# GpSimd adds the halo mask of the first tile to the bias tile; TensorE's one-row mask products go

## What was changed

The mask value (0 or -30000) becomes a column of the constants. For t = 1 GpSimd adds it in place to 128 columns of the head's bias tile before each step: first columns 0 to 127, then, once VectorE has read the tile, columns 128 to 255, and so on. The query blocks of t = 1 are taken from last to first, as the last block sees the fewest halo keys. Each of the 64 steps of VectorE in t = 1 waits for its GpSimd addition instead of for the bias transfer. The row of ones, the mask row and its two transfers are gone.

```diff
-def step_of(i):
-    return 2 * (i // 8) + i % 2, i % 8 // 2
+def step_of(t, i):
+    qb = i % 8 // 2
+    return 2 * (i // 8) + i % 2, NB - 1 - qb if t == 1 else qb
...
         def scores(item):
...
-                w.wait_ge(self.mask_in, "mask")
-                w.wait_ge(self.set_done, "ones2")
...
-                    masked = old and t == 1
-                    ins = e.matmul(out[:, lo:hi], lhsT=self.QT[...], rhs=rhs, start=True, stop=not masked)
-                    if masked:
-                        ins = e.matmul(out[:, lo:hi], lhsT=self.ones2[r0:r0 + 1, :], rhs=self.mrow[r0:r0 + 1, 0:hi - lo], start=False, stop=True)
+                    ins = e.matmul(out[:, lo:hi], lhsT=self.QT[...], rhs=rhs, start=True, stop=True)
...
         def top(item):
...
-            w.wait_ge(self.bias_in[s], (t, h))
+            if t == 1:
+                w.wait_ge(self.bias_masked, i)
+            else:
+                w.wait_ge(self.bias_in[s], (t, h))
...
+        def mask_bias(i):
+            h, place = 2 * (i // 8) + i % 2, i % 8 // 2
+            s = (NH + h) % NBIAS
+            if place:
+                w.wait_ge(self.z_done, (1, i - 2))
+            else:
+                w.wait_ge(self.bias_in[s], (1, h))
+            part = self.bias[:, s, place * 128:place * 128 + 128]
+            e.tensor_scalar(out=part, in0=part, scalar1=self.hmask_sb, scalar2=None, op0=ALU.add).then_inc(
+                self.bias_masked.sem, self.bias_masked.add(i))
...
+        for i in range(64):
+            work.append((AT[("soft", 1, i - 2)] if i >= 2 else AT[("q", 1, 0)], 3, i, mask_bias, i))
```

More of the change, by code:

```diff
@@ L539, in declare @@
         self.bias_t = self.dram_in("bias_t", [NH, 128, 640])
-        self.hmask = self.dram_in("hmask", [2, 512], BF16)
         self.out = nc.dram_tensor("out", [N_OUT, D], F32, kind="ExternalOutput").ap()
@@ L591, in declare @@
         self.cmask_sb = small[:, 256:257]
+        self.hmask_sb = small[:, 257:258]
         self.gcol = sb("gcol", [128, 4, KC], F32)
@@ L600, in declare @@
         self.hpre = sb("hpre", [128, KC, 2], BF16)
-        self.mrow = sb("mrow", [128, 512], BF16)
-        self.ones2 = sb("ones2", [128, 128], BF16)
         self.ps = nc.alloc_psum_tensor("ps", [128, 8, 512], F32)
@@ L609, in signals @@
         self.consts = c("consts", 16)
-        self.mask_in = c("mask_in", 16)
         self.xpre_in = c("xpre_in", 16)
@@ L650, in signals @@
         self.z_done = c("z_done")
+        self.bias_masked = c("bias_masked")
         self.PT_done = c("PT_done")
@@ L862, in scores @@
             if i0 == 0:
-                w.wait_ge(self.mask_in, "mask")
-                w.wait_ge(self.set_done, "ones2")
                 w.wait_ge(self.kq_done, ("q", t, KC - 1))
-            qb = step_of(i0)[1]
+            qb = step_of(t, i0)[1]
             q0 = qb * 128
@@ L877, in scores @@
                     rhs = self.KT[r0:r0 + 64, fc, (t - 1) % 2 if old else t % 2, k0:k0 + hi - lo]
-                    masked = old and t == 1
-                    ins = e.matmul(out[:, lo:hi], lhsT=self.QT[r0:r0 + 64, fc, q0:q0 + 128], rhs=rhs, start=True, stop=not masked)
-                    if masked:
-                        ins = e.matmul(out[:, lo:hi], lhsT=self.ones2[r0:r0 + 1, :], rhs=self.mrow[r0:r0 + 1, 0:hi - lo], start=False, stop=True)
+                    ins = e.matmul(out[:, lo:hi], lhsT=self.QT[r0:r0 + 64, fc, q0:q0 + 128], rhs=rhs, start=True, stop=True)
                 if (h2, c0) == (0, 512):
@@ L895, in values @@
             _, t, i = item
-            h, qb = step_of(i)
+            h, qb = step_of(t, i)
             if i % 8 == 0:
@@ L1421, in pool_program @@
         e.memset(self.tres[:], 0.0).then_inc(self.set_done.sem, self.set_done.add("tres"))
-        e.memset(self.ones2[:], 1.0).then_inc(self.set_done.sem, self.set_done.add("ones2"))
         w.wait_ge(self.set_done, "half")
@@ L1511, in load_bias @@
             e.dma_start(out=self.bias[:, s, :], in_=self.bias_t[h]).then_inc(self.bias_in[s].sem, self.bias_in[s].add((t, h)))
-        def mask_rows():
-            e.dma_start(out=self.mrow[0:1, :], in_=self.hmask[0:1, :]).then_inc(self.mask_in.sem, self.mask_in.add("mask"))
-            e.dma_start(out=self.mrow[64:65, :], in_=self.hmask[1:2, :]).then_inc(self.mask_in.sem, self.mask_in.add("mask"))
         e.dma_start(out=self.small_sb, in_=self.small).then_inc(self.consts.sem, self.consts.add("all"))
@@ L1542, in sp_program @@
                 work.append((i, 5, NH * t + h, load_bias, (t, h)))
-        work.append((AT[("ada", 1, 0, 0)], 7, 0, mask_rows, ()))
         for _, _, _, run, args in sorted(work, key=lambda x: x[:3]):
@@ L1625, in _common_inputs @@
     f = np.float32
-    hm = np.zeros((2, 512), dtype=ml_dtypes.bfloat16)
-    if seq_start:
-        hm[:] = NEG
     small = np.zeros((128, 272), dtype=f)
@@ L1635, in _common_inputs @@
     small[:, 256] = 0.0 if seq_start else 1.0
+    small[:, 257] = NEG if seq_start else 0.0
     return {
@@ L1640, in _common_inputs @@
         "bias_t": _bias_tile(attn_rel_bias[0]),
-        "hmask": hm,
     }
```

## The program it belongs to

```python
kb = lax.dynamic_slice_in_dim(k_pad, n * CHUNK, BAND, axis=1)
vb = lax.dynamic_slice_in_dim(v_pad, n * CHUNK, BAND, axis=1)
scores = jnp.einsum("bqhd,bkhd->bhqk", qc, kb).astype(jnp.float32) + bias[None]
valid = key_slot >= (LEFT_CHUNKS - n) * CHUNK
scores = jnp.where(valid[None, None, None, :], scores, NEG_INF)
p = jax.nn.softmax(scores, axis=-1).astype(vb.dtype)
return jnp.einsum("bhqk,bkhd->bqhd", p, vb)
```

## The kernel as it stood

| what | value |
|---|---|
| time, median of 3 executions | 1943.41 us (1939.66 to 1944.47) |
| span of the profiled execution, slowest core (core 1) | 1939.9 us (other cores from 1926.9 us) |
| TensorE matmul busy | 1848.2 us, 95% |
| VectorE / ScalarE / GpSimd busy | 980.7 (51%) / 798.3 (41%) / 197.3 us (10%) |
| one-row mask products (L881) | 88 matmuls, starts 908.8 to 1107.8 us, busy 23.84 us |
| their shapes | 48 of 128 columns, 16 of 256, 16 of 384, 8 of 512 |
| VectorE bias and bound (L1270) | 256 instructions of 817 ns, 209.0 us |
| GpSimd instruction on 128x1 (L1414) | 303 ns |

### Its profile

One profiled execution on the slowest core, in us unless ns is written; L12 is line 12 of the kernel. 1 busy time (PEld: TensorE's weight loads), 2 busy tenths in 40 slices (PEclk: granted clock), 3 DMA queues, 4 the chain that ended last, 5 costly groups with the idle time before them and its releaser, 6 DMA issues. The chain is left out here.

```text
span 1939.9 us, 30547 instructions; the slowest of 8 cores (1926.9 to 1939.9 us)
## 1 busy us (share of the span) xinstructions
PE 1848.2 (95%) x12240; PEld 932.9 (48%) x12240; DVE 980.7 (51%) x1908; ACT 798.3 (41%) x1551; POOL 197.3 (10%) x410
## 2 busy tenths in 40 slices
PE   2999999989999999999999979999999999999998
PEld 1554444434444444444554535555455554554443
DVE  0566656423333334322664525765477547885532
ACT  3544554322322223243454433655546535544311
POOL 2001112101111010011010110000200002000100
PEclk8999999989999999999999989999999999999999
DMA  9958989956777776369799999524674447542851
GB/s 178 187 148 175 227 191 197 213 117 136 119 135 140 122 160 188 87 207 169 138 160 147 174 252 264 193 104 138 235 255 174 136 153 254 184 139 103 269 193 60
DMA packets 85493, 330.86 MB, mean 171 GB/s; under 512 B 7652, under 2 KB 7782, under 8 KB 69480
## 3 DMA queue, kind: packets, MB, share of 16 engines
q1 hardware_dynamic: 53720, 235.05, 36.8%
q0 software_dynamic: 31632, 93.85, 32.8%
HBM read 384.98 MB, written 63.44 MB: 231 GB/s over the span
## 5 line engine op out<-in xcount | busy, mean ns | idle before, releaser
L803 PE MATMUL ps<-hT,slot 128*128 128x512 bf16 x4512 | 1019.5, 381 | 11.2 <-DMA slot<-wunits 6.0
L803 PEld LDWEIGHTS ps<-hT,slot 128*128 128x128 bf16 x4512 | 426.0, 98 | 500.7 <-issue 7.8
L836 PE MATMUL ps<-slot,act 128*128 128x512 bf16 x1840 | 417.7, 382 | 4.8 <-DVE tres L1240 3.3
L1053 ACT ACTIVATE P<-z,stats 128x640 bf16<-128x640 f32 x256 | 212.1, 828 | 336.6 <-DVE stats L1270 269.4
L836 PEld LDWEIGHTS ps<-slot,act 128*128 128x128 bf16 x1840 | 175.3, 98 | 206.5 <-issue 5.0
L1240 DVE TENSOR_TENSOR tres<-ps,G 128x512 f32<-128x512 f32 x144 | 99.3, 691 | 285.8 <-ACT junk L1025 252.4
L1035 ACT ACTIVATE th<-ps 128x512 f32<-128x512 f32 x198 | 116.6, 589 | 298.4 <-PE ps L803 298.3
L1193 DVE SCALAR_TENSOR_TENSOR th<-th,ps 128x512 f32<-128x512 f32 x198 | 135.8, 686 | 191.0 <-ACT th L1035 190.3
L1270 DVE CUSTOM_DVE_ANT_0 z<-ps,bias 128x640 f32<-128x640 f32 x256 | 209.0, 817 | 29.1 <-PE ps L881 20.5
L1025 ACT ACTIVATE junk<-ps 128x512 bf16<-128x512 f32 x144 | 85.8, 596 | 243.1 <-PE ps L836 240.7
L1278 DVE COPY PT<-ps 128x640 bf16<-128x640 bf16 x256 | 124.5, 486 | 114.0 <-PE ps L891 113.4
(11 more groups left out here) (83 smaller groups left out, 1144.6 us busy)
## 6 DMA issues: line engine op xcount, KB each, us to landing
slot<-wbf SPq DMA_DIRECT2D x96, 1024.0 KB, 7.7
x<-x SPq DMA_DIRECT2D x139, 512.0 KB, 6.5
slot<-wunits POOLq DMA_DIRECT2D x28, 1024.0 KB, 19.5
wbf<-wlater POOLq DMA_DIRECT2D x23, 1024.0 KB, 16.3
bias<-bias_t SPq DMA_DIRECT2D x64, 320.0 KB, 5.4
slot<-wlater POOLq DMA_DIRECT2D x16, 1024.0 KB, 28.0
x<-xa SPq DMA_DIRECT2D x28, 512.0 KB, 12.1
x<-wunits POOLq DMA_DIRECT2D x24, 512.0 KB, 7.8
```

The costliest lines, as they stand in the source:

```text
L803: ins = e.matmul(ps[:, bank, :], lhsT=W[:, kc, c0:c0 + 128], rhs=hT[:, kc, :], start=(kc == 0), stop=(kc == KC - 1))
L836: ins = e.matmul(ps[:, bank, :], lhsT=lhsT, rhs=W[:, j - j0, :], start=(j == 0), stop=(j == last - 1))
L1053: e.activation(out=self.P[:, i % 3, :], in_=self.z[:, i % 2, :], func=AF.Exp, bias=self.st(96 + i % 3), scale=-1.0, accum_out=self.st(104 ...
```

## Measured

Change in run time: -0.48%.

| | before | after |
|---|---|---|
| time, median of 4 executions each | 1942.18 us (1939.66 to 1944.47) | 1931.97 us (1930.80 to 1933.09) |
| ratio, 95% interval | | 0.9952 (0.9937 to 0.9966) |
| span of the profiled execution (its time) | 1939.9 us | 1929.5 us (1931.25 us) |
| TensorE matmul busy | 1848.2 us, 95% | 1821.8 us, 94% |
| GpSimd busy | 197.3 us, 10% | 236.2 us, 12% |

The change is faster by 10.2 us, about 0.5%. A score group is here all the products of one query block for two heads, from the first one's start to the start of what follows. In the last row a step's time is the start of VectorE's bias instruction. Of the runs further down, executions with one die at a much lower clock are left out; their medians are of the others.

What follows compares the result with a forecast made beforehand. The prediction took TensorE to bound tile 1's attention, with DMA full from 1000 us on. Mask products of 18 us, taken as 15 us saved, less what returns as waits for weights, left 10 us: 1933 us, range 1925 to 1942 us.

Steps and rivals of the forecast that it cites:

- TensorE sets the pace in the attention of tile 1: Attention of tile 1, 908.8 to 1107.8 us: TensorE busy 49.97 and 48.71 of 50 us, so removed work comes straight off.
- The products cost 18 us by their starts: 88 mask products in tile 1's attention: 0.16 to 0.32 us each by columns, 18 us summed, 15 us taken as saved.
- a switch of weights that might stay: Part of each mask product's start-to-start step, which may stay with the score products; hence 15 us instead of 18.
- GpSimd's addition takes 0.4 to 0.8 us: 64 additions of 128x128 in tile 1's attention, 25 to 50 us on nearly idle GpSimd, each ending well before needed.
- its way to a slower kernel: Additions hold up weight transfers and row statistics in GpSimd's queue: saving lost plus 7 us, 1950 us; slower given 0.07.
- The transfers give back what is saved behind 1000 us: DMA engines full from 1000 us on: about half the saving largely becomes a longer wait for weights, 10 us remain.
- the wait of 7.9 us: TensorE's single wait for weights after 1000 us in the kernel before, expected to lengthen as products go.
- 1933 us: Whole kernel: forecast time after 10 us saved at the end; chance 0.72 for faster by over 0.3%.

## Review

### Why the prediction came out as it did

**The main cause.** The change made the kernel 10.2 us faster (1942.18 to 1931.97 us, ratio 0.9952, 0.9937 to 0.9966) because 88 one-row products left TensorE in a stretch that it paces: its score groups there fell from 38.7 to 14.3 us. With these products left out alone, and nothing in their place, the kernel took 0.9951 of before, the same. It is only 10 us because the DMA engines, and not TensorE, then set the pace: with six transfers of 1 MB moved out of the stretch in both kernels, the change is worth 18.3 us (1931.5 to 1913.2 us). The time from the first step of tile 1 to the first step of tile 2 puts the causes apart:

| us, median of 8 cores | transfers as before | six of them early |
|---|---|---|
| before | 269.2 | 253.8 |
| products left out alone | 262.5 | 230.0 |
| the change | 262.1 | 235.9 |

Point by point:

- *TensorE sets the pace in the attention of tile 1, so its saving comes off directly.* This held for 48 of the 64 steps, in which the kernel gained 19.8 us, and then no longer.
- *The products cost 18 us by their starts, and 15 us is what goes.* This is the term that was mis-sized. The score groups went from 38.7 to 14.3 us, 24.4 us. The forecast read a product's cost from its own start to the next start, 17.9 us for all, and took 3 us off for a switch of weights that might stay. Nothing stayed. And each start-to-start step holds only the pause behind the mask product, not the one ahead of it. TensorE makes a pause of about 0.105 us wherever the number of rows changes: a score product has 64 rows, a mask product 1, and the big products of the FFN and of the next tile have 128. In the kernel before, the start of a product lies 104 to 106 ns (medians) behind the last column of the one ahead at each change between 64 rows and 1, and 3 ns where 128 rows follow 128. With its mask products the 32 groups have 144 such pauses more than without; the forecast's reading took in 88, one for each product, and the other 56 are 5.9 us. 17.9 and 5.9 make 23.8 of the 24.4 us. With the same mask products gathered at the end of each group, the groups took 22.0 us in place of 38.7, so 16.7 of the 24.4 us were a matter of order, 11.8 of them pauses by count. What in the engine makes the pause is not shown. The Trainium skill, TensorE: Matmul & The Clock Gate, "Part 3: Packing small matmuls — row/col tiling", says that a weight load overlaps products in flight only when it goes to another row group. The rows here do not bear that out and so do not explain the pauses by it: eight big products, each with a weight load of its own (98 ns on record) for all 128 rows, follow each other every 0.216 us, 512 columns each, with no gap for a load.
- *GpSimd's addition takes 0.4 to 0.8 us and ends well before it is needed.* It took 0.60 us, and VectorE waited for none. But each addition waits for VectorE in GpSimd's queue, and statistics stand behind it. The forecast saw that as its way to a slower kernel, at 17 us. It is real and small: 5.8 us for additions and block order together, seen only with the transfers moved, of which 3.9 us are waits of TensorE for VectorE's copies and about 1.7 us, by estimate, a lower clock behind such a wait. In the change as made it is wholly hidden behind the wait for weights (262.1 us with the additions, 262.5 us without).
- *The transfers give back what is saved behind 1000 us, about half, and 10 us remain.* The mechanism was right and the size too small: 5 us were forecast, and in this stretch 24.4 us turned into 7.1, so 17 us were given back. On the profiled core the waits for weights rose from 13.0 to 26.7 us and those for VectorE's copies from 3.9 to 10.4 us. The forecast had expected the wait of 7.9 us to grow; instead one of 22.6 us came up some 80 us earlier, for other weights. The Trainium skill, DMA: Bandwidth & Descriptors, "Issuing engines are not separate DMA queues", says that transfers share the same 16 DMA engines whoever issues them; here GpSimd's nine transfers that nobody waited for were what the weights queued with, and the wait went when six of them did.
- *1933 us.* It was 1932.0, but that is luck in the number, as two errors offset each other: 9 us too little saved on TensorE and 12 us too little given back. What remains, 7.1 us in the stretch, is less than the 10.2 us of the times. Of the profiled execution's lead, 1.5 us (median of the cores) lies ahead of the attention, where nothing was changed but two tiny transfers: TensorE waits there once for x<-wunits, 9.5 us before and 7.1 after on core 1, and from 1.3 to 14.6 us on the cores of the other runs that were looked at. That part is not shown to belong to the change.

### What to carry to other kernels

Price an instruction that you remove by the whole group around it, with and without it. Here each one-row product between products of 64 rows brought a pause of 0.105 us on both sides, and putting the one-row products together at the end of the group took 43% off the groups with no work removed. Before you book a saving, look at the DMA share of the windows in which it falls: near 1.0, the saving becomes a wait, and transfers that nobody needs yet are then worth more than the work saved (moving six and making the change: 29 us together, the change alone 10). An in-order queue that is 10% busy can still hold up others, when what is put into it waits for a third engine.

### What was not expected of the hardware

- TensorE pauses where the number of rows of its products changes: by the starts 99 to 106 ns (medians) between 128, 64 and 1 rows, whichever half of the rows is used, against 3 ns between products of 128 rows with different weights.
- Mask products gathered behind their group: three, of 512, 384 and 128 columns with one row each, took 0.32 us together; spread out, the one of 512 columns alone moved the next start by 0.32 us.
- The granted clock of TensorE stood at 1.00 up to the long wait and averaged 0.76 in the 50 us that hold it (0.97 there before), so part of that window ran at the lower of its two levels (1.2 and 2.4 GHz). The wait itself did, and then the stretch from 1070.2 to 1073.8 us, at 0.50: products of 128x512 right behind the wait show as 2.74 us for 6, where from 1074.42 us on 11 show as 2.55 us. By estimate, half of the 3.6 us, 1.8 us, was lost to the clock on top of the wait.
